# A query stage of a decoder step: one weight split ahead of a turning copy, weight loads ahead of stores, gate gathers one pair sooner

## The diff under test

Three things are moved, and nothing is added or left out. On ACT the turning of the key rows (`turn_rows(0)`) moves from ahead of the split of tile 3 to behind it; on DVE it moves from ahead of the second pair to behind the low part of tile 3. (Tiles are counted from 0, so tile 3 is the fourth.) On SP both weight loads of a pair are issued ahead of the pair's two stores. And the store of `gn` with its 48 gathers moves from behind the last pair into the third pair, between its loads and its stores.

```diff
--- before.py
+++ after.py
@@ -401,28 +401,32 @@
                 col = bass.ds(MG_COL + P * j, P)
                 halved_weights(s, C_MG + j, w_in_v[:, 0:8, col], w_in_v[:, 8:16, col])
 
-            def q_pair(i, last=False):
+            def sample_gates():
+                sp.wait_ge(S["gates_done"], 1)
+                sp.dma_start(gate_d, gn[:]).then_inc(S["gn_stored"], 16)
+                sp.wait_ge(S["gn_stored"], 16)
+                for r in range(3):
+                    for n in range(HEADS):
+                        sp.dma_start(gs[NT * n:NT * n + NT, :, r], gate_d[:, 16 * r + n].rearrange("(b t) -> t b", t=NT),
+                                     allow_slow_non_contiguous=True).then_inc(S["gs_loaded"], 16)
+
+            def q_pair(i, gates=False, last=False):
                 for s in range(2):
                     if last:
                         gate_weights(s, s)
                     else:
                         weights(s, C_Q + 2 * i + s + 2, w_in_v[:, :, bass.ds(Q_COL + P * (2 * i + s + 2), P)])
+                if gates:
+                    sample_gates()
+                for s in range(2):
                     sp.wait_ge(S["acc_free"], A_Q + 2 * i + s + 1)
                     sp.dma_start(qT_d[bass.ds(2 * i + s, 1)].rearrange("m p n -> p (m n)"), zT[s][:])\
                         .then_inc(S[f"zT_stored{s}"], 16)
 
-            with sp.Fori(0, 3) as i:
+            with sp.Fori(0, 2) as i:
                 q_pair(i)
+            q_pair(2, gates=True)
             q_pair(3, last=True)
-
-            sp.wait_ge(S["gates_done"], 1)
-            sp.dma_start(gate_d, gn[:]).then_inc(S["gn_stored"], 16)
-            sp.wait_ge(S["gn_stored"], 16)
-            for r in range(3):
-                for n in range(HEADS):
-                    sp.dma_start(gs[NT * n:NT * n + NT, :, r], gate_d[:, 16 * r + n].rearrange("(b t) -> t b", t=NT),
-                                 allow_slow_non_contiguous=True).then_inc(S["gs_loaded"], 16)
-
 
             nsa_v = w_nsa[0].rearrange("(k p) n -> p k n", p=P)
             bpool_v = w_bpool[0].rearrange("(k p) n -> p k n", p=P)
@@ -851,6 +855,8 @@
                         turn_rows(1)
                         act.wait_ge(S["half_full0"], 16)
                     hi(C_Q // 2 + i + s, 1 - s, A_Q + j)
+                    if j == 2:
+                        turn_rows(0)
 
             def hidden(kv):
 
@@ -875,7 +881,6 @@
                 turn_block(act_copy, 0).then_inc(S["crow_turned"], 1)
 
             q_pair(0)
-            turn_rows(0)
             q_pair(1)
             hidden(0)
             q_pair(2)
@@ -1294,7 +1299,9 @@
             def q_pair(i):
                 for s in range(2):
                     lo(C_Q + 2 * i + s + 1, 1 - s)
-                    if (i, s) == (3, 1):
+                    if (i, s) == (1, 0):
+                        turn_rows(0)
+                    elif (i, s) == (3, 1):
                         turn_rows(1)
                     dve.wait_ge(S["acc_ready"], A_Q + 2 * i + s + 1)
                     dve.wait_ge(S[f"zT_stored{s}"], 16 * (6 + i))
```

## What the kernel has to compute

```python
def project_in(x, g, w):
    z = rmsnorm(x, g) @ w
    q, kc, ks, kw, ng, u, mg = jnp.split(z, SPLITS, axis=-1)
    ...
def compress(rows, pe, w1, w2):          # once for keys, once for values
    blk = rows.reshape(n, nb, BLK, N_KV, HEAD_DIM) + pe[None, None, :, None, :]
    flat = blk.transpose(0, 1, 3, 2, 4).reshape(n, nb, N_KV, BLK * HEAD_DIM)
    return jax.nn.gelu(flat @ w1) @ w2
```

## The kernel as it stood

| | |
|---|---|
| time before, median of 3 (lowest to highest) | 3231.97 us (3228.66 to 3235.92) |
| the profiled execution's own time | 3228.8 us |
| its span in the trace | 3227.3 us |
| PE busy | 3145.3 us (97%) |
| DVE busy | 1570.8 us (49%) |
| ACT busy | 920.9 us (29%) |
| share of PE in the chain that ended last | 91% |
| mean granted TensorE clock | 0.984 of full speed |
| the query stage in the trace | about 369 to 484 us from the start |

### One profiled run, no edit

The page is one execution under the profiler, slowest core; times in us unless marked ns, Lnnn a source line. Parts: engine busy times, 40 slices in busy tenths (PEclk is TensorE's granted clock), DMA queues, the critical chain, the costliest instruction groups (busy, mean ns, idle before and its releaser), DMA issues.

```text
span 3227.3 us, 56825 instructions
## 1 busy us (share of the span) xinstructions
PE 3145.3 (97%) x23163; PEld 3039.9 (94%) x23163; DVE 1570.8 (49%) x1788; ACT 920.9 (29%) x1222; POOL 329.0 (10%) x545
## 2 busy tenths in 40 slices
PE   7999998999999999999999999999999999999997
PEld 6999997888888889999999999999999999999996
DVE  5222423555555555333387777777743333333334
ACT  3111222333333332121143333333321112112122
POOL 3720113111111100000000000000000000000000
PEclk7999998999999999999999999999999999999998
DMA  6254454333334324444424444343363323332322
GB/s 183 72 145 122 122 142 121 96 88 98 101 95 108 86 76 128 134 121 126 129 84 129 121 118 127 107 129 118 112 223 107 108 90 107 109 118 78 107 81 69
DMA packets 453789, 366.16 MB, mean 113 GB/s; under 512 B 18349, under 2 KB 423405, under 8 KB 452494
## 3 DMA queue, kind: packets, MB, share of 16 engines
q1 hardware_dynamic: 424358, 266.42, 28.8%
q0 software_dynamic: 29360, 98.76, 10.0%
HBM read 312.80 MB, written 60.28 MB: 116 GB/s over the span
## 4 chain that ended last, share of the span: by engine, by line
PE 91%; DVE 4%; DMA 2%; issue 2%; ACT 1%; POOLq 0%; SPq 0%; POOL 0%; DVEq 0%; ACTq 0%
PE PS L1820 59%; PE PS L2196 20%; PE PS L2033 3%; PE PS L2026 2%; PE PS L2145 1%; PE PS L2012 1%; PE PS L1854 1%; DMA xn<-in_x_sample_dram 1%; DVE ffn_lo L1748 1%; PE PS L2014 1%; ACT w_hi L807 1%; PE PS L1900 1%; PE PS L2059 0%; PE PS L2115 0%; PE PS L1997 0%
## 5 line engine op out<-in xcount | busy, mean ns | idle before, releaser
L807 ACT ACTIVATE w_hi<-raw 128x2048 fp32r<-128x2048 f32 x158 | 302.5, 1915 | 1074.6 <-PE PS L1820 1049.1
L1820 PE MATMUL PS<-movA_hi,w_hi 128*128 128x288 f32 x2464 | 545.7, 303 | 12.0 <-DVE w_lo L1208 6.8
L1820 PE MATMUL PS<-movA_hi,w_lo 128*128 128x288 f32 x2464 | 529.5, 297 | 0.0
L1820 PE MATMUL PS<-movA_lo,w_hi 128*128 128x288 f32 x2464 | 529.3, 297 | 0.0
L1820 PE MATMUL PS<-ffn_hi,w_hi 128*128 128x288 f32 x2048 | 440.4, 297 | 4.6 <-DVE ffn_lo L1748 3.8
L1820 PE MATMUL PS<-ffn_lo,w_hi 128*128 128x288 f32 x2048 | 439.3, 296 | 0.0
L1820 PE MATMUL PS<-ffn_hi,w_lo 128*128 128x288 f32 x2048 | 439.3, 296 | 0.0
L1208 DVE TENSOR_TENSOR w_lo<-raw,w_hi 128x2048 fp32r<-128x2048 f32 x158 | 360.6, 2282 | 153.4 <-ACT w_hi L807 153.4
L1820 PEld LDWEIGHTS PS<-movA_hi,w_hi 128*128 128x128 f32 x2464 | 397.2, 190 | 32.0 <-issue 21.4
L1820 PEld LDWEIGHTS PS<-movA_hi,w_lo 128*128 128x128 f32 x2464 | 399.1, 190 | 0.0
L1820 PEld LDWEIGHTS PS<-movA_lo,w_hi 128*128 128x128 f32 x2464 | 398.7, 190 | 0.0
(11 more groups left out here) (326 smaller groups left out, 4702.5 us busy)
## 6 DMA issues: line engine op xcount, KB each, us to landing
b<-in_w_up_dram SPq DMA_DIRECT2D x128, 512.0 KB, 4.2
raw<-in_w_down_dram SPq DMA_DIRECT2D x64, 1024.0 KB, 5.4
raw<-in_w_in_dram SPq DMA_DIRECT2D x64, 512.0 KB, 5.0
raw<-in_w_in_dram SPq DMA_DIRECT2D x29, 1024.0 KB, 5.8
ffn_scratch<-ffn_out POOLq DMA_DIRECT2D x32, 576.0 KB, 4.0
ffn_raw<-ffn_scratch POOLq DMA_DIRECT2D x16, 1152.0 KB, 7.9
raw<-in_w_o_dram SPq DMA_DIRECT2D x16, 1024.0 KB, 6.0
mg_scratch<-zT SPq DMA_DIRECT2D x32, 288.0 KB, 2.2
```

The source lines that it names most:

```text
L807: act.activation(w_hi[slot][:], raw[slot][:], ACT.Copy).then_inc(S["split_hi"], 1)
L1820: ins = pe.matmul(dst[:, h, :], w, x[:, k, HALF * h:HALF * h + HALF], start=first and j == 0 and a == 0, stop=last and j == len(ks) - 1 an ...
```

## A guess before measuring

The prediction took PE to bound the kernel where the change acts; 6.9 us from the query stage plus 1.5 us at attention's start made 8.4 us, from 3232.0 to about 3224 us, expected between 3219 and 3230.

## Measured

Run time stayed within half a per cent, down by 0.32%.

The kernel takes 3221.45 us after the change (median of 12 runs, 3217.86 to 3227.50), against 3231.03 us before (12 runs, 3227.46 to 3235.92). The ratio is 0.9968, with a 95% interval of 0.9960 to 0.9977, so the change saves 7 to 13 us; the medians differ by 9.6 us.

A forecast was written before the change was run, and what follows sets the result against it.

The forecast's parts named there:

- The split ahead of the turning saves 4.7 us of idle: Query stage, ahead of tile 3: splitting when tile 1 ends, before the key rows are turned, removes 4.7 us of PE idle.
- Another 2.2 us come back from the clock: Query tile 3: its first 7.1 us ran at a granted clock of 0.69; full speed would save another 2.2 us.
- What follows moves along: After the key product: value-row loads, their turning and attention's loads start from its end, so all 6.9 us carry through.
- The way in which it could have become slower by the prediction: Value rows' turning, 0.5 us slack: gathers delaying their loads by 16.7 us would give about 3240 us; slower by over 0.2%: 0.05.
- The merge-gate loads out of the way of attention's: 1 to 2 us: Start of attention: third and fourth merge-gate loads land before attention's loads, cutting idle by 1 to 2 us.
- The loads ahead of the stores bring nothing: Query stage, SP queue: issuing weight loads ahead of stores alone gains nothing, as no tile waited for its load.
- first gain: Query stage around tile 3: 4.7 us of idle and 2.2 us of low clock, 6.9 us together.

## Review

### Why the prediction was right

The main cause of the 9.6 us saved is that two waits of TensorE are shortened: the 4.7 us idle ahead of the fourth query tile (tile 3) with the slow clock behind it (4.7 us and some 2.1 us by these two, 6.0 us over the whole stage with the moved turning alone), and 5.4 us of the idle at the start of attention, both read from the traces. With the moved turning alone the kernel took 8.0 us less (3225.5 against 3233.5 us), with the SP queue's part alone 6.7 us less (3226.8 us); each removed or cut its own wait in the trace and left the other. How much the second adds to the first is clear in the traces only: with the moved turning and the early weight loads but the gathers in their old place, so with the full idle at attention's start, the kernel saved 9.4 us against its own runs before, as much as the whole change. The prediction was 3224 us (3219 to 3230), a gain of 8.4 us; measured were 3221.45 us and 9.6 us (7 to 13).

- **The split ahead of the turning saves 4.7 us of idle.** Right. ACT used to turn the key rows (from 385.6 to 395.6 us) while tile 2 was running and split tile 3 only then; now it splits at 381.4 us, the idle is 0, and tiles 2 and 3 are one run of 25.8 us.
- **Another 2.2 us come back from the clock.** Right, within 0.1 us. Before, tile 3 took 14.99 us, at a granted clock of 0.69 in its first 7.1 us, and in the second trace 15.16 us at 0.67; after, 12.9 us (half of the run of 25.8 us) at 1.00. The Trainium skill, "TensorE: Matmul & The Clock Gate" (Part 1, the HAM clock gate), says that the engine's default state is throttled and activity releases it. The trace agrees for this place: the low level stood right behind 4.7 us of idle and is absent without it. In attention the clock also fell with TensorE busy throughout, so in this kernel idle is not all that stands ahead of a fall.
- **What follows moves along.** Right: the key product ended 7.4 us earlier and the value product began 6.8 us earlier; 0.6 us of both is no gain of the change, as tile 2 itself began that much earlier in this trace. The rows' turning was not held up by more than it could bear: it ended at 467.75 us, 0.3 us before PE wanted it. The slack was thin, as feared: ACT's split for the first merge-gate tile waited 2.6 us for its load, which the SP queue had issued late behind the gathers, and DVE's half of the turning stands behind that split. The way in which it could have become slower by the prediction, gathers that hold the value rows up by 16.7 us, did not come: the rows landed at 445.7 us, 9.2 us sooner than before.
- **The merge-gate loads out of the way of attention's: 1 to 2 us.** The mechanism was right, the term mis-sized: it measured 5.4 us. Two parts were behind it. With the gate loads alone put back onto attention's last loads, the last load took 5.4 us instead of 1.8 and the kernel 3.8 us more by the medians (the intervals overlap). By pricing the term at 1 to 2 us I had taken the 5.36 us of that load in the trace before for mostly its own time; two thirds of it, 3.5 us, is gone once the 2 MB of weights are out of its way. And the gathers, to which the prediction gave no price of their own there, cost 1.9 us more: with only them beside attention's loads the store of the compressed values took 4.3 instead of 2.2 us, and the load 2.3 us. The Trainium skill, "DMA: Bandwidth & Descriptors" (Queues, rings and completion order), says that each DMA engine takes turns between the queues that have work for it, packet by packet. The traces fit that, though they don't show the turns themselves: a 4 KB load of GpSimd's queue took 1.8 us with SP's queue empty, and 5.4 us with its weight loads in flight.
- **The loads ahead of the stores bring nothing.** With the gathers put back and these loads kept, the idle stretches were those of the moved turning alone (0 and 8.9 us), and the stage 0.5 us shorter. The times allow a gain of a microsecond or so, and don't show one.
- **What the prediction did not have:** the low-clock stretches in attention. From the first matmul of the third query tile to attention's first transpose the trace is 11.9 us shorter (109.8 against a mean of 121.6 us), and 9.6 us are measured, so about 2.3 us may be given back in a typical run (an estimate from these two numbers, and inside the interval of 7 to 13 us, so not shown); in the traced run of the change it was 7.5 us (628.6 against 621.1 us over seven of attention's eight rounds), which is why the two traces differ by only 4.4 us. With the gathers in their old place the traced run lost 1.9 us there (623.0 us), which may be why that kernel's time is as low as that of the whole change; with one trace of each this is not shown. So the nearness of the total is in part luck: a term under-sized by 3.9 us met a first gain 0.9 us below its 6.9 in the stage, and, at least in the traced run, a loss that was not foreseen.

### What to carry to other kernels

When an engine waits for rows that have not landed, look what work of its own is already ready and put that first: a 2 us split ahead of a 10 us copy cost the copy nothing and gave TensorE 4.7 us of idle and some 2 us of slow clock back. When the next stage starts behind a chain of small, dependent DMAs, look at everything else in flight in that window, whichever queue issued it: here a small load landed in 1.8 us alone and in 5.4 us beside bulk loads, and the store ahead of it paid 1.9 us more beside the gathers, so each link of the chain had its own price. And compare the same stage between two traces by its own start and end, since a later stage may lose part of what this one won.

### What the runs showed of the hardware that was not expected

- The 48 gathers move 0.2 KB each, yet a 40 KB store issued beside them took 3.9 to 4.3 us in five traces, and 2.2 to 2.5 us in three without them.
- The last small load of attention took 5.3 to 5.6 us in five traces with the merge-gate loads beside it, 1.8 us in two with none, and 2.3 us with gathers only.
- TensorE's granted clock fell to its lower level for 3 to 7 us with no idle right ahead of it, behind a run of small matmuls, in rounds two to five of attention in all six traces of kernels with a part of the change and in neither trace before (those have such a stretch in the eighth round, one also in the seventh); a round then took 89.8 to 91.5 us instead of 89.0.
